# GpSimd makes both parts of four weight chunks in a six-layer float32 model

## The edit

In the last attention pass of each of the four layers of the first block, GpSimd now makes `wlo` as well as `whi` for one chunk, the first of the feed-forward network. VectorE leaves out these two halves in each of the four passes, and in the first two kinds some of its other splits move to other iterations. GpSimd's casts now take a whole half (128 x 2048) in one instruction, also for the chunks whose `wlo` stays on VectorE; after the cast of a half that it splits wholly, it subtracts before it goes to the next half. In the first kind, GpSimd's cast of this chunk no longer waits for the rotation (rope) of the late query chunk. TensorE waits for `wlo` on the semaphore of the engine that makes it.

```diff
--- before.py
+++ after.py
@@ -176,7 +176,7 @@
 
         raw_full = [[sem(f"raw_full{q}_{h}") for h in range(2)] for q in range(SLOTS)]
         hi_done, lo_done = sem("hi_done"), sem("lo_done")
-        pool_hi = sem("pool_hi")
+        pool_hi, pool_lo = sem("pool_hi"), sem("pool_lo")
         lin_done = sem("lin_done")
         aev, dev = sem("act_evacuated"), sem("dve_evacuated")
         draw_full = [sem("draw_full0"), sem("draw_full1")]
@@ -219,7 +219,7 @@
         lin_at, fin, early = {}, {}, {}
 
 
-        hi_by_pool = set()
+        hi_by_pool, lo_by_pool = set(), set()
         n = dict(lin=0, part=0, w=0, d=0, aev=0, dev=0, tp=0, sg=0, turn=0, rope=0, seg=0, unit=0, stat=0, ffn=0, gb=0,
                  xr=0, h=0, ttr=0, p=0, pt=0, pta=0, nb=0, rel=0, conv=0, hga=0, hgd=0, hgp=0, sel=0, inn=0)
 
@@ -375,10 +375,11 @@
             n["unit"] += len(units)
             return (o_done, n["unit"])
 
-        def pool_splits(ws, after=None):
-
-            hi_by_pool.update(ws)
-            add("pool_splits", ws=ws, after=after)
+        def pool_splits(his, both=()):
+
+            hi_by_pool.update((*his, *both))
+            lo_by_pool.update(both)
+            add("pool_splits", his=his, both=both)
 
         def halves(src):
 
@@ -528,7 +529,7 @@
                 q1["kind"] = "fill"
                 q1_in = (dev, n["dev"])
                 w1 = n["w"]
-                pool_splits([w1, w1 + 1])
+                pool_splits([w1, w1 + 1], [w1 + 2])
                 part(q1, 0, 5)
                 turn(tks[1], q_ok, qT[:, 0:4], by=BY)
                 first = (turn_done, n["turn"])
@@ -536,7 +537,6 @@
                 q1_rope, ok = rope(heads(tk), 8, 0, q1_in, inside=True)
                 q1_turn = turn_inside(tk, ok, qT[:, 4:8], by=BY)
                 q1_ok = (turn_done, n["turn"])
-                pool_splits([w1 + 2], ok)
                 hv = halves(r)
                 pairs = []
                 for h0 in range(0, 16, 2):
@@ -554,8 +554,7 @@
                     pairs.append(two)
                 att = paired(pairs, first, SB, OB, lambda q, w: (2 * (q % 2) + w) * 386, lambda q, w: w * 384,
                              fill=[(q1, 0, 3)], ropes={3: q1_rope}, turns={3: q1_turn},
-                             splits={0: (w1, (0,)), 1: (w1, (1,)), 4: (w1 + 1, (0,)), 5: (w1 + 1, (1,)), 6: (w1 + 2, (0,)),
-                                     8: (w1 + 2, (1,))},
+                             splits={1: (w1, (0,)), 2: (w1, (1,)), 4: (w1 + 1, (0,)), 5: (w1 + 1, (1,))},
                              groups={4: [(0, 2)], 6: [(1, 4)], 8: [(2, 6)]}, turned=hv,
                              parts={5: [(0, 0, 0, 2), (0, 1, 0, 2)], 7: [(0, 0, 2, 4), (0, 1, 2, 4)], 8: [(1, 0, 0, 4)],
                                     9: [(0, 0, 4, 6), (0, 1, 4, 6)]})
@@ -633,10 +632,9 @@
                     else:
                         w1 = n["w"]
                         hv = halves(r)
-                        pool_splits([w1, w1 + 1, w1 + 2])
+                        pool_splits([w1, w1 + 1], [w1 + 2])
                         att = paired(pairs, first, fill=[(st, 0, 2)],
-                                     splits={1: (w1, (0,)), 4: (w1, (1,)), 5: (w1 + 1, (0,)), 6: (w1 + 1, (1,)),
-                                             8: (w1 + 2, (0,)), 9: (w1 + 2, (1,))},
+                                     splits={1: (w1, (0,)), 4: (w1, (1,)), 5: (w1 + 1, (0,)), 6: (w1 + 1, (1,))},
                                      groups={2: [(0, 0)], 3: [(1, 0)], 6: [(2, 4)]}, turned=hv,
                                      parts={4: [(0, 0, 0, 2)], 5: [(0, 0, 2, 4)], 7: [(0, 0, 4, 6)],
                                             8: [(0, 1, 0, 4), (1, 0, 0, 2)], 9: [(0, 1, 4, 6), (1, 0, 2, 4)]}, **banked)
@@ -690,11 +688,11 @@
                                         needs_v=v_ok[h // 8] if h % 8 == 0 else None))
                     pairs.append(two)
                 w1 = late[0]["w"]
-                pool_splits([w1 + 1, w1 + 2, w1 + 3, w1 + 4, w1 + 5])
+                pool_splits([w1 + 1, w1 + 2, w1 + 3, w1 + 4], [w1 + 5])
                 att = paired(pairs, first, SB, OB, lambda q, w: (2 * (q % 2) + w) * 384, lambda q, w: w * 384,
                              fill=[(late[0], 0, 1.4), (late[1], 1.4, 2.8), (late[2], 2.8, 5)], ropes=ropes_, turns=turns_,
                              splits={0: (w1 + 1, (0, 1)), 2: (w1 + 2, (0, 1)), 4: (w1 + 3, (0, 1)), 6: (w1 + 4, (0,)),
-                                     7: (w1 + 4, (1,)), 8: (w1 + 5, (0,)), 9: (w1 + 5, (1,))},
+                                     7: (w1 + 4, (1,))},
                              groups={5: [(0, 2)], 6: [(1, 4)], 8: [(2, 6)]}, turned=hv,
                              parts={6: [(0, 0, 0, 2)], 7: [(0, 0, 2, 4)], 8: [(0, 1, 0, 4), (1, 0, 0, 2)],
                                     9: [(1, 0, 2, 4), (0, 0, 4, 6), (0, 1, 4, 6)]})
@@ -891,11 +889,13 @@
             full.append(count[w % SLOTS])
 
 
-        hi_at, made = {}, [0, 0]
-        for w in range(WIDE):
-            for h in range(2):
-                made[w in hi_by_pool] += 1
-                hi_at[w, h] = ((hi_done, pool_hi)[w in hi_by_pool], made[w in hi_by_pool])
+        hi_at, lo_at = {}, {}
+        for at_, by, sems in ((hi_at, hi_by_pool, (hi_done, pool_hi)), (lo_at, lo_by_pool, (lo_done, pool_lo))):
+            made = [0, 0]
+            for w in range(WIDE):
+                for h in range(2):
+                    made[w in by] += 1
+                    at_[w, h] = (sems[w in by], made[w in by])
 
         def wide(buf, w, nkc, ncols):
             return buf[:, w % SLOTS, 0:nkc * ncols].rearrange("p (k n) -> p k n", n=ncols)
@@ -1070,19 +1070,17 @@
                         pool.dma_start(lbp[:, l, :], hg_lower[l].rearrange("(h p) -> p h", p=P),
                                        allow_slow_non_contiguous=True).then_inc(late_loaded, 16)
                 elif st["kind"] == "pool_splits":
-                    if st["after"]:
-                        pool.wait_ge(*st["after"])
-                    for w in st["ws"]:
+                    for w in (*st["his"], *st["both"]):
                         _, nkc, ncols = chunks[w]
                         for h in range(2):
+                            ks = slice(h * nkc // 2, (h + 1) * nkc // 2)
+                            hi, lo, src = (wide(buf, w, nkc, ncols)[:, ks, :] for buf in (whi, wlo, raw))
                             pool.wait_ge(*freed(w, h))
                             pool.wait_ge(raw_full[w % SLOTS][h], full[w])
-                            for e in range(2):
-                                ks = slice((2 * h + e) * nkc // 4, (2 * h + e + 1) * nkc // 4)
-                                ins = pool.tensor_copy(wide(whi, w, nkc, ncols)[:, ks, :], wide(raw, w, nkc, ncols)[:, ks, :])
-                                if e == 0:
-                                    step.did(ins)
-                            ins.then_inc(pool_hi, 1)
+                            pool.tensor_copy(hi, src).then_inc(pool_hi, 1)
+                            if w in lo_by_pool:
+                                pool.wait_ge(*hi_at[w, h])
+                                pool.tensor_tensor(lo, src, hi.bitcast(F32), ALU.subtract).then_inc(pool_lo, 1)
                 elif st["kind"] == "abias":
                     for s_, v in st["after"]:
                         pool.wait_ge(s_, v)
@@ -1481,7 +1479,7 @@
             def split_lo(w, halves=(0, 1)):
 
                 splitting[0] = 2 * w + halves[-1] + 1
-                if w >= WIDE:
+                if w >= WIDE or w in lo_by_pool:
                     return
                 _, nkc, ncols = chunks[w]
                 for h in halves:
@@ -2223,7 +2221,7 @@
                         if t == 0 and b == 0 and kk % 2 == 0:
                             pe.wait_ge(ready, max(v[kk + 1] for v in values))
                         if t == 0 and b == 0 and kk in (0, nkc // 2):
-                            pe.wait_ge(lo_done, 2 * w + 1 + (kk > 0))
+                            pe.wait_ge(*lo_at[w, int(kk > 0)])
                         for q, (xx, ww) in enumerate(((xh, wh), (xl, wh), (xh, wl))):
                             if st["turned"]:
                                 o, c0 = slice(b * SEQ, (b + 1) * SEQ), (2 * t + b) * P
@@ -2244,7 +2242,7 @@
                     if rows and k % 2 == 0:
                         pe.wait_ge(ready, values[t][k + 1])
                     if first and k in (0, KC // 2):
-                        pe.wait_ge(lo_done, 2 * w + 1 + (k > 0))
+                        pe.wait_ge(*lo_at[w, int(k > 0)])
                     for q, (xx, ww) in enumerate(((xh, wh), (xl, wh), (xh, wl))):
                         mm = pe.matmul(banks[bank][:, :], xx[:, k, t * P:(t + 1) * P], ww[:, k, :],
                                        start=(k == 0 and q == 0), stop=(k == KC - 1 and q == 2))
@@ -2323,7 +2321,7 @@
                             for k in range(4):
                                 if t == 0 and k % 2 == 0:
```

(2 more changed lines are left out.)

## The computation

```python
def first_block(x, positions, ...):
    cos, sin = rope_tables(positions)
    for i in range(4):
        kind, j = i % 3, i // 3
        if kind == 0:      # sliding window, 16 query and 4 key heads, sinks, biases
            h = mixer_a(x, a_w_qkv[j], a_b_qkv[j], a_sinks[j], a_w_o[j], a_b_o[j], cos, sin)
        elif kind == 1:    # three dilated groups, merged by their softmax denominators
            h = mixer_b(x, b_w_qkv[j], b_w_o[j], cos, sin)
        else:              # block attention
            h = mixer_c(x, c_w_qkv[j], c_w_o[j], cos, sin)
        x = layer_norm(ALPHA * x + h, ln_g[i, 0], ln_b[i, 0])
        x = layer_norm(ALPHA * x + swiglu(x, w_gate_up[i], w_down[i]), ln_g[i, 1], ln_b[i, 1])
    return x

def swiglu(x, w_gate_up, w_down):
    gate, up = split(x @ w_gate_up)
    return (silu(gate) * up) @ w_down
```

## Baseline

| | before |
|---|---|
| median of 3 runs | 2474.58 us (2474.23 to 2475.17) |
| the profiled execution | 2475.17 us, span 2473.4 us, mean granted clock 0.996 |
| TensorE busy (PE) | 2394.7 us, 97% of the span |
| VectorE busy (DVE) | 1520.3 us, 61% |
| ScalarE busy (ACT) | 1109.4 us, 45% |
| GpSimd busy (POOL) | 192.1 us, 8% |

### One profiled run, no edit

One profiled execution on the slowest core, in us unless ns is written; L12 is line 12 of the kernel. 1 busy time (PEld: TensorE's weight loads), 2 busy tenths in 40 slices (PEclk: granted clock), 3 DMA queues, 4 the chain that ended last, 5 costly groups with the idle time before them and its releaser, 6 DMA issues.

```text
span 2473.4 us, 32090 instructions
## 1 busy us (share of the span) xinstructions
PE 2394.7 (97%) x13024; PEld 1982.1 (80%) x13024; DVE 1520.3 (61%) x2090; ACT 1109.4 (45%) x1575; POOL 192.1 (8%) x206
## 2 busy tenths in 40 slices
PE   6899999999999999998999999999999999999999
PEld 5688887787888778886888878887888878987887
DVE  7755555547546575468655676776565576676553
ACT  3444344444444444334344455564444455564442
POOL 4100002011000320002100100000100000000000
PEclk9999999999999999999999999999999999999999
DMA  6365443343553445542754335353754434445642
GB/s 217 127 231 181 160 170 137 136 169 132 194 204 136 171 170 194 198 157 103 255 204 154 132 136 205 120 204 128 272 191 167 141 112 177 147 172 177 236 170 87
DMA packets 263121, 418.99 MB, mean 169 GB/s; under 512 B 12192, under 2 KB 149408, under 8 KB 262976
## 3 DMA queue, kind: packets, MB, share of 16 engines
q1 hardware_dynamic: 258112, 400.15, 45.8%
q0 software_dynamic: 4864, 16.80, 1.9%
HBM read 415.86 MB, written 1.05 MB: 169 GB/s over the span
## 4 chain that ended last, share of the span: by engine, by line
PE 84%; DVE 10%; ACT 2%; issue 2%; DMA 1%; POOL 1%; SPq 0%; DVEq 0%; ACTq 0%; POOLq 0%
PE bank_L L2249 37%; PE bank_L L2233 17%; PE bank_S L2542 7%; PE bank_O L2542 7%; PE bank_L L2230 3%; DVE wlo L1490 3%; PE bank_T L2525 1%; PE bank_S L2249 1%; PE bank_S L2233 1%; PE bank_O L2410 1%; PE bank_T L2190 1%; DVE sm L1903 1%; ACT whi L1142 1%; PE bank_O L2233 1%; DVE pts L1918 1%
## 5 line engine op out<-in xcount | busy, mean ns | idle before, releaser
L1490 DVE TENSOR_TENSOR wlo<-raw,whi 128x2048 fp32r<-128x2048 f32 (+1 forms) x332 | 716.3, 2178 | 255.8 <-ACT whi L1142 255.2
L1142 ACT ACTIVATE whi<-raw 128x2048 fp32r<-128x2048 f32 (+1 forms) x298 | 530.5, 1806 | 52.7 <-DMA raw<-in_w_in 20.2
L2249 PE MATMUL bank_L<-whi,xt_hi 128*128 128x512 f32 x1376 | 546.7, 397 | 7.0 <-DVE wlo L1490 5.2
L2249 PE MATMUL bank_L<-wlo,xt_hi 128*128 128x512 f32 x1376 | 538.4, 391 | 0.0
L2249 PE MATMUL bank_L<-whi,xt_lo 128*128 128x512 f32 x1376 | 537.5, 391 | 0.0
L2233 PE MATMUL bank_L<-whi,xt_hi 128*128 128x512 f32 (+1 forms) x800 | 316.7, 396 | 4.9 <-DVE wlo L1490 2.9
L2233 PE MATMUL bank_L<-wlo,xt_hi 128*128 128x512 f32 (+1 forms) x800 | 308.6, 386 | 0.0
L2233 PE MATMUL bank_L<-whi,xt_lo 128*128 128x512 f32 (+1 forms) x800 | 307.9, 385 | 0.0
L2249 PEld LDWEIGHTS bank_L<-whi,xt_hi 128*128 128x128 f32 x1376 | 259.2, 188 | 60.0 <-issue 6.1
L1370 ACT ACTIVATE tok<-bank_L 128x256 f32<-128x256 f32 x132 | 50.7, 384 | 569.7 <-PE bank_L L2249 569.7
L2249 PEld LDWEIGHTS bank_L<-wlo,xt_hi 128*128 128x128 f32 x1376 | 259.2, 188 | 55.5
(11 more groups left out here) (334 smaller groups left out, 3358.9 us busy)
## 6 DMA issues: line engine op xcount, KB each, us to landing
raw<-in_w_gate_up SPq DMA_DIRECT2D x176, 512.0 KB, 5.7
raw<-in_w_in SPq DMA_DIRECT2D x72, 1024.0 KB, 6.4
draw<-in_w_down SPq DMA_DIRECT2D x44, 1024.0 KB, 6.1
raw<-in_ffn_w_up SPq DMA_DIRECT2D x88, 512.0 KB, 5.6
raw<-in_b_w_qkv SPq DMA_DIRECT2D x36, 1024.0 KB, 6.9
draw<-in_ffn_w_down SPq DMA_DIRECT2D x22, 1024.0 KB, 6.2
raw<-in_w_lift SPq DMA_DIRECT2D x32, 512.0 KB, 4.2
raw<-in_a_w_qkv SPq DMA_DIRECT2D x12, 1024.0 KB, 8.7
```

Source lines behind the costliest of these rows:

```text
L1142: act.activation(wide(whi, w, nkc, ncols)[:, ks, :], wide(raw, w, nkc, ncols)[:, ks, :], ACT.Copy) \
L1490: dve.tensor_tensor(wide(wlo, w, nkc, ncols)[:, ks, :], wide(raw, w, nkc, ncols)[:, ks, :], wide(whi, w, nkc, ncols)[:, ks, :].bitcast(F32 ...
L2249: mm = pe.matmul(banks[bank][:, :], xx[:, k, t * P:(t + 1) * P], ww[:, k, :], start=(k == 0 and q == 0), stop=(k == KC - 1 and q == 2))
```

## Forecast, written ahead of the run

The prediction took TensorE, busy 97% of the span, to bound the kernel. About 3 us back in the dilated and block attentions less 2 us lost in the first kind gave about -1 us: 2473.5 us, range 2467 to 2481.

## Measured

The kernel now needs 1.0% more time.

The change made the kernel slower: 2499.14 us median (2494.41 to 2509.21, four runs) against 2474.40 us (2473.46 to 2475.17), a ratio of 1.0105 with a 95% interval of 1.0074 to 1.0138 (estimated from the single runs; the two medians alone give 1.0100). The profiled execution took 2503.97 us, with a span of 2502.2 us and a mean granted clock of 0.990.

A forecast was written before the change was run, and what follows sets the result against it.

The forecast's parts named there:

- this contention: GpSimd and VectorE hinder each other: a rope product of 0.26 us alone took 1.13 us between casts.
- the upper bound: GpSimd's subtraction of a half: one to two passes of a cast of 2 x 1.3 us, at most 5.2 us.
- The step that failed first: First kind of attention: stalls at copies of sinks against 4.4 us saved, a loss of about 1 us in each of two.
- the 4 to 6 us forecast: First kind of attention: VectorE's stalls beside GpSimd, as sinks are copied in every iteration and VectorE has no idle time.
- the saving: VectorE loses eight subtractions of about 2.2 us: 4.4 us for each attention, 17.4 us in all.
- the prediction's own way to a loss: First kind: VectorE's stalls all reach TensorE, 5 us in each attention, nothing given back: about 2482 us; slower had 0.18.
- The second failed step: Dilated and block attentions: about 1.5 us back in each, expected without contention.
- The third failed step: All attentions: TensorE's waits for VectorE's copies of transposes, queued behind splits, bound a freer VectorE's gain at 10.5 us.
- the 10.5 us: TensorE's waits for VectorE's copies of the transposes over all attentions, 6.4 and 4.1 us: the most a freer VectorE gives.

## Review

### Why the prediction was wrong

The main cause: GpSimd's subtraction of 4.5 us holds up a VectorE operation that reads two operands from SBUF and starts while it runs, until it ends. So an operation of the late query's rotation (rope) took 4.55 us instead of 0.3, and VectorE's own splits took 5.9 to 6.6 us instead of 2.2; TensorE waits behind them. With a fill that reads nothing in place of the subtraction, the same orders and waits gave 2479.1 instead of 2499.1 us, so about 20 of the 24.7 us lost are the subtraction's. The Trainium skill, "SBUF — State Buffer", section "Who interferes with whom", states this as an exclusive lock: a VectorE instruction with two SBUF inputs contends with a GpSimd instruction that reads SBUF and not with one that only writes it, and the second to issue stands for the whole instruction. The traces agree: 4.55 us beside the subtraction, 0.29 and 0.28 us beside the fill of 1.80 us, and 1.3 us where the subtraction was cut into four instructions of 1.26 us.

Point by point:

- The prediction named this contention, and it bounded the subtraction at 2.6 to 5.2 us; it took 4.5 us, nearer the upper bound. That the bound held is in part luck: its 1.3 us for a cast is a mean that counts casts which themselves stood; the median was 1.05 us, and two passes by that are 4.2 us. The Trainium skill, "GPSIMD Engine Reference", section 3.1, gives 4497 ns for an addition of that size, and the trace agrees with 4.49 to 4.56 us.
- The step that failed first is what the contention was charged to. It was put on the copies of the attention sinks alone, so on the first kind of attention alone, with 1 us of loss for each of the two. The rope, although the prediction named one of its operations as held up by a cast, and VectorE's remaining splits were left out. The first attention lost 9.7 us, its rope standing 7.7 us (1.98 + 4.55 + 1.97 less three times 0.28). With the old wait for the rope put back, the rope was free and a copy of sinks stood for 3.93 us instead, and the kernel still took 2496.9 us. In the fourth attention the rope was free too, and two copies stood for 1.81 and 3.94 us instead of 0.16: 5.4 us of stalls, inside the 4 to 6 us forecast. It lost 4.3 us and not 1, some 1.2 of them in a longer wait for the rope (3.90 us after 2.74), whose split ahead of it had moved. So the copies do collide as predicted, but the stalls do not cancel against the saving; this is nearest to the prediction's own way to a loss, stalls that reach TensorE with nothing given back.
- The second failed step is the sign in the dilated and block attentions: 1.5 us back in each was forecast, since nothing was seen to collide there. They lost 4.5 and 9.6 us, in splits that stood behind subtractions and, in the dilated one, in TensorE's clock behind them.
- The third failed step is the worth of a freer VectorE. TensorE's waits for the copies out of PSUM were taken as time that the splits cause. With the fill, the dilated and block attentions moved by -0.2 and +0.1 us, and in the block attention TensorE's wait of 2.2 us for these copies stayed 2.2 us: the eight subtractions taken off VectorE were worth nothing that can be measured. They had stood where TensorE had other work: in the block attention of the kernel before, no wait of TensorE follows the two that were dropped (from 890.03 us, up to 910 us). Nor did the 10.5 us bound what VectorE can cost or give: it counts the waits for these copies alone, and TensorE's waits for the rope, 8.2 us in the kernel before with 2.7 us at once in the first attention, were not in it. VectorE was also not without idle time there, as the prediction had it: it stood idle for 3.49 us behind the rope, waiting for TensorE's scores. The two engines wait for each other in turn at this place, so a longer rope reaches TensorE in full.
- A cost that the prediction did not have is TensorE's clock. After the 11.5 us pause in the first attention the granted clock was 0.55 from 80 to 90 us, near the lower of its levels, 1.2 GHz; before the change, behind a pause of 2.7 us, it was 0.83 from 70 to 80 us. Over the first attention TensorE's idle time grew by 8.4 us (9.3 to 17.7) and its busy time for the same products by 1.3 us (52.7 to 54.0); in the dilated one idle grew by 1.8 and busy by 2.6 us.
- That the feed-forward chunk is wanted late was right: no wait for a rest (`wlo`) that GpSimd made shows among TensorE's waits.

The longer casts are a minor part: alone in the kernel before, they gave 2476.3 us, about 2 us more, up to 4 us within the noise and not clear of zero. Splits moved to other iterations in the first kind alone; the dilated attention only drops two halves, though the description of the change names both kinds. What the moved splits did alone was not tried, but the traces price them in the first attention: with the rope free, TensorE waited 3.89 us for it where the splits had moved, and 2.73 us with the longer casts alone. The wait of 11.54 us is then the 2.74 us of before, 1.15 us by the later split, and 7.65 us of standing rope. With the fill, the three later attentions did not move, the fourth with the same moved splits among them. Its remaining 5 us lie mostly in the first attention (+3.2 us), where TensorE waited 5.59 us for the rope: 2.74, the same 1.15, and 1.70 us that a rope operation stood behind the cast. Of the +1.3 us behind the attentions no cause was sought.

### What to carry to other kernels

GpSimd and VectorE are not two independent engines where both read SBUF: price a move between them by the length of one GpSimd instruction, charged to each VectorE operation with two SBUF inputs (here also to small copies) that can start beside it, small ones on TensorE's path first. Ask before that whether the relief is on the path at all; busy time taken from an engine whose waiters had other work gives nothing back. Where work must stay on GpSimd, shorter instructions bound the stall: four instructions for each subtraction gave back 10.6 of 24.7 us.

### What was not expected of the hardware

A copy of only two elements for each partition waits for GpSimd as well: 3.93 us beside the subtraction, and 1.30 us beside a fill that reads nothing, where the rope's operations with two inputs went on. The Trainium skill, "SBUF — State Buffer", section "Who interferes with whom", counts copies among the instructions that can run in a two-port mode, and such a one as contending with GpSimd. The run with the fill agrees with 1.30 us against 0.16 us alone, though no row shows in which mode this copy ran.

Which of two engines stands was decided by a tenth of a microsecond: in one execution each, the block attention with the same code lost 9.6 us when the subtraction came 0.1 us before the split, and 3.2 us when both began together, the split took its usual 2.26 us and the subtraction 6.68 us.
